# ScalarE's function set with both Ln and Exp, loaded by hand in front of norms and attentions

**Profiler page.** How to read it: one execution, slowest core, us unless ns; L and a number is a source line. 1 busy time by engine, 2 the same in 40 slices (tenths; PEclk the granted TensorE clock), 3 DMA queues, 4 the chain that set the end, 5 groups by cost and what they waited for, 6 DMA issues and landing times. The chain is left out here.

```text
span 3704.6 us, 33251 instructions
## 1 busy us (share of the span) xinstructions
PE 3068.9 (83%) x14068; PEld 2424.2 (65%) x14068; DVE 1210.7 (33%) x1889; ACT 1081.2 (29%) x1426; POOL 1053.4 (28%) x302
## 2 busy tenths in 40 slices
PE   6999687658866999788879999996779559878997
PEld 4888465458854888577657877775557226566775
DVE  1110233344412110234223432323331745257721
ACT  3222333311133222333232322222232223333322
POOL 3443222201122443333332323222222002233332
PEclk9999798879988999899999999998888679789998
DMA  3222111100011222122211132221111011112221
GB/s 113 95 92 94 48 60 46 63 4 1 1 46 46 92 94 89 67 80 84 76 63 57 69 102 77 74 74 57 46 46 66 0 44 49 55 58 80 84 78 65
DMA packets 39859, 234.37 MB, mean 63 GB/s; under 512 B 4248, under 2 KB 4376, under 8 KB 19360
## 3 DMA queue, kind: packets, MB, share of 16 engines
q1 hardware_dynamic: 37216, 224.66, 17.5%
q10 hardware_dynamic: 2496, 7.59, 0.7%
HBM read 227.96 MB, written 4.28 MB: 63 GB/s over the span
## 5 line engine op out<-in xcount | busy, mean ns | idle before, releaser
L356 POOL TENSOR_TENSOR slot_lo<-slot,slot_hi 128x2048 fp32r<-128x2048 f32 (+2 forms) x242 | 967.4, 3998 | 1981.0 <-ACT slot_hi L348 1958.3
L306 PE MATMUL bank<-ffn_h_hi,slot_hi 128*128 128x512 f32 x1056 | 420.4, 398 | 81.0 <-POOL ffn_h_lo L585 34.7
L348 ACT CAST slot_hi<-slot 128x2048 fp32r<-128x2048 f32 (+2 forms) x242 | 404.7, 1672 | 226.4 <-PE bank L306 195.2
L306 PE MATMUL bank<-ffn_h_lo,slot_hi 128*128 128x512 f32 x1056 | 417.7, 396 | 0.0
L306 PE MATMUL bank<-ffn_h_hi,slot_lo 128*128 128x512 f32 x1056 | 417.0, 395 | 0.0
L306 PEld LDWEIGHTS bank<-ffn_h_hi,slot_hi 128*128 128x128 f32 x1056 | 202.3, 192 | 131.7 <-issue 53.6
L306 PE MATMUL bank<-dil_xs_hi,slot_hi 128*128 128x512 f32 x640 | 267.5, 418 | 19.2 <-DVE dil_V L1831 19.2
L306 PE MATMUL bank<-dil_xs_hi,slot_lo 128*128 128x512 f32 x640 | 252.7, 395 | 0.0
L306 PE MATMUL bank<-dil_xs_lo,slot_hi 128*128 128x512 f32 x640 | 251.7, 393 | 0.0
L306 PEld LDWEIGHTS bank<-ffn_h_hi,slot_lo 128*128 128x128 f32 x1056 | 202.3, 192 | 42.9
L306 PEld LDWEIGHTS bank<-ffn_h_lo,slot_hi 128*128 128x128 f32 x1056 | 202.7, 192 | 42.2
(11 more groups left out here) (487 smaller groups left out, 5479.7 us busy)
## 6 DMA issues: line engine op xcount, KB each, us to landing
slot<-in_wstream SPq DMA_DIRECT2D x158, 1024.0 KB, 4.8
slot<-in_wstream SPq DMA_DIRECT2D x48, 704.0 KB, 3.9
slot<-in_wstream SPq DMA_DIRECT2D x35, 512.0 KB, 3.3
group_natural<-O ACTq DMA_DIRECT2D x1, 2112.0 KB, 12.8
O<-group_natural ACTq DMA_DIRECT2D x4, 528.0 KB, 8.3
x<-in_x SPq DMA_DIRECT2D x1, 2048.0 KB, 9.1
dsab_skew<-bias_by_distance ACTq DMA_DIRECT2D x1, 2048.0 KB, 8.1
out_x<-x SPq DMA_DIRECT2D x1, 2048.0 KB, 7.1
```

The costliest lines, as they stand in the source:

```text
L306: return self.p.matmul(out, w, rhs, start=start, stop=stop, skip_group_check=True)
L348: self.a.copy(self.b[f"slot_hi{w % 2}"][:, 0:cols], self.b[f"slot{w % 2}"][:, 0:cols]).then_inc(*self.up("a.slot_hi", w))
L356: self.g.tensor_tensor(self.b[f"slot_lo{w % 2}"][:, 0:cols], self.b[f"slot{w % 2}"][:, 0:cols], self.b[f"slot_hi{w % 2}"][:, 0:cols].bitca ...
```

**Timings so far.**

- median of 3: 3703.59 us
- profiled execution: 3705.92 us (span 3704.6 us)
- PE busy: 3068.9 us (83%)
- DVE busy: 1210.7 us (33%)
- ACT busy: 1081.2 us (29%), 1426 instructions
- POOL busy: 1053.4 us (28%)
- mean granted clock of TensorE: 0.909

**Computes.**

```python
def rmsnorm(x, g, eps=NORM_EPS):
    xf = x.astype(jnp.float32)
    y = xf * lax.rsqrt(jnp.mean(xf * xf, axis=-1, keepdims=True) + eps)
    return (y * g.astype(jnp.float32)).astype(x.dtype)
...
    for l in range(DEPTH):
        h = rmsnorm(x, ffn1_pre_g[l])
        x = x + FFN_RES * rmsnorm(swiglu(h, ...), ffn1_post_g[l])
        h = rmsnorm(x, mix_pre_g[l])
        ...
        x = x + rmsnorm(y, mix_post_g[l])
```

**Patch.** A helper asks for the set `natural_log_exp_and_others`, and eight functions call it. `moment_act` is the square loop of every RMS norm.

```diff
+def roots_next(m):
+
+    m.a.preload_act_table_set("natural_log_exp_and_others")
+
+
 def moment_act(m, tag, src, sq):
+    roots_next(m)
     for k in range(KT):
...
 def diff_attention_act(m):
+    roots_next(m)
     m.a.wait_ge(*m.got("p.lam"))
...
 def keys_act(m):
     a, b = m.a, m.b
     rs, tmp, lw = b["rw_rs"], b["rw_tmp"], b["rw_lw"]
+    roots_next(m)
     n0, wide = m.const_at["reset"]
...
 def group_norm_act(m):
     yT, dev, sq, rs = group_norm_views(m)
+    roots_next(m)
     m.a.wait_ge(*m.got("v.dev", 3))
...
 def layer_norm_act(m, tag, l, y, norm):
     a, sq, rstd = m.a, m.b[norm + "_sq"], m.b[norm + "_rstd"]
+    roots_next(m)
     for k in range(KT):
...
 def dilated_act(m):
     a, b = m.a, m.b
+    roots_next(m)
     split_act(m, "dil xs", m.x, "dil_xs")
...
 def mlstm_act(m):
     a, b = m.a, m.b
     tmp = b["mh_den"][0:4]
+    roots_next(m)
     n0, wide = m.const_at["pick"]
...
 def dsa_all_act(m):
+    roots_next(m)
     qkv = lambda n: qkv_act(m, "dsa", "dsa_", n)
```

**After the run.** Faster: a run takes 0.53% less time than it did.

The changed kernel takes 3684.16 us (median of 5 runs, 3679.84 to 3691.61) against 3703.59 us before (median of 5, 3703.38 to 3706.23): ratio 0.9947, 95% interval 0.9936 to 0.9958. The profiled execution took 3688.03 us, with a span of 3686.7 us. The range had been 3681 to 3697 us; the time lies in it, 5 us better than the likeliest case.

The account below looks back on a forecast made before the run. The change was taken to act where TensorE stands still, waiting behind ScalarE's 1.28 us function-set loads. Terms stated as -17.1 + 2.3, nearly -15 us, gave 3688.8 us; predicted 3689 us, range 3681 to 3697.

Parts of the forecast that it names:

- the likeliest case: Whole kernel: 3689 us predicted; faster by over 0.2% had chance 0.84, within 0.2% 0.13, slower 0.03.
- The load before Ln is hidden, the one before Exp exposed: Final norm: load before Ln runs beside the last summing matmul, costs about 0.1 us; the one before Exp is fully exposed.
- In eight RMS norms the load in front of the squares takes back what Exp gives: Eight of nine RMS norms: 1.28 us off, 1.28 on, 0.1 gained each, 0.8 us in all.
- The first norm gives 2.6 us: First RMS norm: already has a load before its squares, and both later loads are exposed; 2.6 us gained.
- Layer norms 1.4 us each: Two layer norms: new load falls into the 9.8 us wait for VectorE; 1.4 us gained each, 2.8 in all.
- Group norm and keys 2.6 us: Group norm and keys: these also wait, so 1.3 us gained each, 2.6 in all.
- Gates 2.6, mLSTM heads 4.5, index norm 0.6 us: Gates lose two loads behind a 19.3 us wait; in mLSTM heads TensorE waits three times for the normed output.
- Differential attention perhaps 1.5 us: Differential attention: perhaps 1.5 us gained.
- Dilated attention 1.3 us slower, Tanh 0.6, DSA 0.4: Costs: dilated attention gets a new load before its casts, 1.3 us; Tanh may need one, 0.6; DSA attention 0.4.

**Why the prediction was right, and which of its terms were not.**

The change puts a load of the set with both Ln and Exp in front of norms and attentions. Main cause of the gain: an inverse root was Ln, a load of 1.28 us, Exp; in most of them that load stood on the chain for which the other engines waited, and it is gone from all. At each of the 21 inverse roots Exp came 2.00 us after Ln before and comes 0.72 us after it now. With a call in the mLSTM alone, the kernel took 6.7 us less (ratio 0.9982, interval 0.9973 to 0.9992). With all calls it took 19.4 us less, 3684.16 against 3703.59 us. What kept it from more is also settled: nine of the 17 added loads bring a set that is loaded already, and with only the eight others the kernel took about 30 us less (ratio 0.9920, interval 0.9905 to 0.9935).

The mechanism was right; that the total fell so near is in part luck. The terms of the prediction's sum add up to 18.0 us of gain and not to the 17.1 us that it states, so by its own terms it forecast 3687.9 us and not 3688.8 us. And some of them missed by several us in both directions.

Point by point:

- *The load before Ln is hidden, the one before Exp exposed.* Right. In the final norm Ln came 1.31 us after the last square before and 1.22 us now, beside the last summing matmul; Exp comes 0.71 us after Ln instead of 2.00 us.
- *In eight RMS norms the load in front of the squares takes back what Exp gives; 0.1 us gained each.* The mechanism was right: where the clock stayed, the first square came 1.28 us later and Exp 0.09 us earlier than before. With Ln's load moved in front of the squares and nothing else changed, the kernel took 13.3 us more (interval 7.8 to 18.5 us) for eight norms. With the load moved behind the squares instead, it took 28 us less than before (ratio 0.9924) where the change as made took 19.4 us less. What the prediction didn't ask is whether these loads are needed: it took all as the price of Exp's, and five of the eight norms need none.
- *The first norm gives 2.6 us, since it has a load in front already and loses two.* Wrong, it gives nothing. ScalarE was indeed 2.6 us earlier, but VectorE's first two scalings then ran until GpSimd had finished its pass over the first weight slot. VectorE before, and then in the changed kernel:

```profile
28.72 1.80 DVE L574 SCALAR_TENSOR_TENSOR ffn_pre_sq<-x,cols,ffn_pre_rstd 128x512 f32<-128x512 f32 x2 [28.72 <-ACT ffn_pre_rstd L548]
30.55 0.69 DVE L578 TENSOR_TENSOR ffn_h_lo<-ffn_pre_sq,ffn_h_hi 128x512 fp32r<-128x512 f32 x1
```

```profile
25.75 4.50 DVE L580 SCALAR_TENSOR_TENSOR ffn_pre_sq<-x,cols,ffn_pre_rstd 128x512 f32<-128x512 f32 x2 [25.75 <-ACT ffn_pre_rstd L554]
30.27 0.69 DVE L584 TENSOR_TENSOR ffn_h_lo<-ffn_pre_sq,ffn_h_hi 128x512 fp32r<-128x512 f32 x1
```

  and GpSimd in the changed kernel:

```profile
24.54 4.50 POOL L356 TENSOR_TENSOR slot_lo<-slot,slot_hi 128x2048 fp32r<-128x2048 f32 x1 [24.10 <-ACT slot_hi L348]
```

  GpSimd's pass ends at 29.04 us. The two scalings took 4.50 us instead of 1.80 and end 1.2 us after it. With the load moved behind the squares GpSimd's pass ended 1.7 us later, and the scalings again took 4.49 us and ended 1.2 us after it. The next step in the changed kernel starts 0.28 us earlier than before, which is less than the 0.36 us by which this execution began earlier. The Trainium skill, "SBUF — State Buffer", section "SBUF: two separate sides", says that a VectorE operation with two SBUF inputs and a GpSimd operation that reads SBUF exclude each other for a whole instruction; the durations here agree with that, though no run took GpSimd's pass away to show it.
- *Layer norms 1.4 us each, the added load being hidden in a wait.* Right: -1.38 us in both, with the added load inside the wait for VectorE.
- *Group norm and keys 2.6 us.* Keys gave 2.1 us, in two steps of 1.1 and 1.0. Group norm gave 0.1 us in the changed kernel and 0.9 us with the eight necessary loads alone. Exp came 1.28 us sooner after Ln there too, but the eight matmuls in front of Ln took 6.62 us instead of 5.40 in the changed kernel, and 5.80 us with the eight loads: the clock took back what the load gave.
- *Gates 2.6, mLSTM heads 4.5, index norm 0.6 us.* The direction was right, the size too large: together 7.7 us predicted, 4.3 us between the two traces, and 6.7 us when this call stood alone, of which 1.37 us belong to the norm in front of the third gated layer. Gates and index norm gave 2.1 us of their 3.2. The first three head norms gained 1.29, 1.25 and 1.29 us. In the fourth head 1.6 us went back; but that step, of 1.6 to 3.9 us, is in the traces of all other kernels too, also of those that changed nothing there, so it belongs to the one execution of the kernel before and not to the change.
- *Differential attention perhaps 1.5 us.* The worst-sized term: it gave 5.9 us, and 5.4 us when only the RMS norms had the call. The prediction gives no reason for so little. TensorE hardly waits for the head norm itself (1.3 us for its square, before and after). But ScalarE runs all of it in order, and behind the norm's Exp stands the copy of the next head's V, for which TensorE waits. What it waited for that copy, before and then in the changed kernel (total, times, longest):

```profile
PE bank L788 <- ACT diff_vT L806: 6.1, 4, 1.8
```

```profile
PE bank L794 <- ACT diff_vT L812: 2.7, 4, 0.7
```

- *Dilated attention 1.3 us slower, Tanh 0.6, DSA 0.4.* 1.28 us measured in front of the dilated attention's casts. It is a load of a set that the layer norm in front of it had just used:

```profile
1918.92 0.63 ACT L554 ACTIVATE pool_ln_rstd<-pool_ln_rstd 128x512 f32<-128x512 f32 x1
1920.37 5.36 ACT L1683 ACTIVATE x<-pool_y,cols 128x512 f32<-128x512 f32 x8 [0.82 <-DVE pool_y L1697]
1925.82 1.28 ACT L539 ACT_TABLE_LOAD   x1
1927.11 4.25 ACT L611 CAST dil_xs_hi<-x 128x512 fp32r<-128x512 f32 x8
```

  Tanh got its load and it cost nothing (0.02 us over the stage); the step from the last head norm into DSA is 0.5 us slower with its call and without it, so that is not the cost of a load.
- *Not in the sum: TensorE's clock.* In three norms of the profiled execution the 16 summing matmuls took 6.0 us more than before, at a granted clock of 0.70 to 0.84 against 1.00. In the first of them, behind the first gated layer, that is no property of the change: three other kernels with a load at the same place kept 1.00. In the other two, behind the mixer's output projection and in front of the third gated layer, it went with the load: all three kernels that load in front of these squares lost 1.4 us or more in each, and none of the five that don't. Both loads bring a set that is there already. In the chunks of RWKV, where not one load was touched, the kernel was 3.3 us faster, with a higher granted clock in its first third. The same 579 matmuls in that third, in the kernel before and then in the changed kernel (the second number is the length, the granted clock is the number in front of the DMA share):

```profile
788.80:877.10 88.30, 74.49 (x579) 70.04 (x578) 34.37 (x56) 16.67 (x32) 12.34 (x9) 0.94 0.00 1
```

```profile
782.30:867.80 85.50, 71.70 (x579) 67.34 (x578) 34.37 (x56) 16.66 (x32) 12.36 (x9) 0.98 0.00 1
```

  Over the chunks the other kernels gained between 0.0 and 3.4 us against the one before; the one with Ln's load moved in front of the squares, which differs from it in no load between differential attention and the output projection, gained 1.3 us there. The two effects have the size of whole terms of the sum and pull in opposite directions. The five runs of the changed kernel spread over 11.8 us, and as far as their clock tells for the same reason: the profiled run of 3688.03 us had a mean of 0.914, that of 3679.84 us 0.917.

So the total came out at -15 predicted and -19.4 us measured by terms that were too large (the first norm) and too small (differential attention), and by clock in both directions. The direction never hung on these: every experiment that removed exposed loads was faster, and the one that exposed loads was slower.

What stays open: how the 19.4 us divide exactly between the loads and the clock. The mean granted clock of the profiled execution was 0.909 before, 0.914 in the changed kernel and 0.916 with the eight loads alone, and no run held it fixed. Open is also why a load in front of the squares lowers the clock in two norms and not in the others. The comparisons of stages are of one execution each.

**What to carry to other kernels.**

Before loading a function set by hand, walk the engine's program and write down which set is loaded at each point. A load is worth its place only where the set changes, and in front of a wait that is there anyway (the layer norms, 1.38 us each) or beside the last matmul, not behind the wait and in front of the first instruction of the chain. There it cost its own 1.28 us, and in two norms of this kernel another 1.4 us or more of TensorE's clock. Here eight loads gave 30 us and seventeen gave 19. A set that holds all functions of a stretch goes on serving the stages behind it: what one call brings is found by following the set, not the function in which the call stands.

**What the runs showed of the hardware.**

- A load between Ln and Exp cost its 1.28 us and nothing more around it: in the kernel before Ln started at 3689.30 us and took 0.69, the load started at 3690.01 and Exp at 3691.30 us. The Trainium skill, "ScalarE: Activation LUTs", section "What `ACT_TABLE_LOAD` costs", gives the same 1283 ns, but adds a drain of about 1380 ns to every switch. No such drain shows in this case's traces, and a switch that is taken out gives 1.25 to 1.38 us.
- A load of a set that is loaded already takes the same 1283 ns as any other: all 17 by hand, nine of them of this kind, have a mean of 1283 ns.
- A load that the compiler places in front of an activation starts at once and overlaps the wait of that activation (0.02 us after the last square in the final norm, while Ln still had to wait for the last summing matmul). One written by hand behind a wait starts after it (5.41 us of idle time in front of the load of the final norm).
- An engine that is made 2.6 us earlier can gain nothing at all when its reader runs beside a third engine: two VectorE scalings took 4.50 instead of 1.80 us beside GpSimd's pass.
